# Last experts: tokens picked on TensorE by a one-hot product in place of row gathers

**Trace summary.** The page is one execution under the profiler, slowest core; times in us unless marked ns, Lnnn a source line. Parts: engine busy times, 40 slices in busy tenths (PEclk is TensorE's granted clock), DMA queues, the critical chain, the costliest instruction groups (busy, mean ns, idle before and its releaser), DMA issues.

```text
span 1989.8 us, 20545 instructions
## 1 busy us (share of the span) xinstructions
PE 1812.1 (91%) x8838; PEld 868.6 (44%) x8838; DVE 632.1 (32%) x1173; ACT 268.9 (14%) x490; POOL 59.9 (3%) x72
## 2 busy tenths in 40 slices
PE   8998999989999989999999999888888888888886
PEld 4777787542343354577554333222222222232222
DVE  7884453352122347964231111111110111111012
ACT  1251100210000045031020000000000000000001
POOL 0000000032110010000000000000000000000000
PEclk9999999989999999999989999999999999999999
DMA  8411325268999932123558999999999999999996
GB/s 230 143 43 43 127 85 225 91 228 345 421 423 420 374 102 86 42 69 138 229 198 339 404 426 428 427 427 428 428 428 427 429 427 428 428 427 429 428 427 274
DMA packets 88160, 593.04 MB, mean 298 GB/s; under 512 B 24832, under 2 KB 26240, under 8 KB 56832
## 3 DMA queue, kind: packets, MB, share of 16 engines
q1 hardware_dynamic: 79360, 563.24, 69.2%
q0 software_dynamic: 4544, 14.68, 2.1%
q10 hardware_dynamic: 4160, 13.75, 1.7%
HBM read 579.06 MB, written 12.59 MB: 297 GB/s over the span
## 4 chain that ended last, share of the span: by engine, by line
PE 60%; DMA 32%; DVE 5%; issue 2%; ACT 1%; another core or an unknown queue 0%; SPq 0%; POOL 0%; ACTq 0%; DVEq 0%
PE ps L253 23%; DMA AR<-in_w_up 18%; PE ps L1392 12%; DMA AR<-in_w_down 9%; PE ps L2575 7%; PE ps L2601 6%; DMA ring<-in_w_up 4%; PE ps L2214 3%; PE ps L827 3%; PE ps L2109 1%; PE ps L267 1%; PE ps L741 1%; PE ps L2556 1%; DMA AR<-in_xT 0%; PE ps L2100 0%
## 5 line engine op out<-in xcount | busy, mean ns | idle before, releaser
L2715 DVE TENSOR_TENSOR XT<-XT,ps 128x512 f32<-128x512 f32 x128 | 82.0, 684 | 784.8 <-PE ps L2556 784.8
L253 PE MATMUL ps<-AR,ring 128*128 128x256 f32 (+1 forms) x904 | 279.4, 462 | 7.6 <-DVE AR L1074 5.1
L2575 PE MATMUL ps<-ring,AR 128*64 128x512 f32 x1008 | 229.1, 597 | 46.6 <-DMA ring<-in_w_up 30.8
L2575 PE MATMUL ps<-AR 128*64 128x512 f32 x1040 | 235.8, 597 | 31.2 <-DMA AR<-in_w_up 25.6
L1392 PE MATMUL ps<-ring,AR 128*32 128x512 f32 x1536 | 253.5, 594 | 6.1 <-issue 2.7
L253 PEld LDWEIGHTS ps<-AR,ring 128*128 128x128 f32 x904 | 172.5, 192 | 104.6 <-issue 79.9
L2575 PEld LDWEIGHTS ps<-ring,AR 128*64 128x64 f32 x1008 | 69.1, 136 | 199.0 <-issue 113.6
L2575 PEld LDWEIGHTS ps<-AR 128*64 128x64 f32 x1040 | 71.7, 136 | 191.6 <-issue 121.0
L253 PE MATMUL ps<-AR 128*128 128x256 f32 (+6 forms) x600 | 123.2, 353 | 7.4 <-DVE AR L1219 2.9
L1392 PE MATMUL ps<-AR 128*32 128x512 f32 x768 | 126.7, 599 | 0.1
L1392 PEld LDWEIGHTS ps<-ring,AR 128*32 128x32 f32 x1536 | 77.7, 110 | 108.5 <-issue 101.7
(11 more groups left out here) (383 smaller groups left out, 1460.9 us busy)
## 6 DMA issues: line engine op xcount, KB each, us to landing
AR<-in_w_gate SPq DMA_DIRECT2D x33, 2048.0 KB, 35.2
AR<-in_w_down SPq DMA_DIRECT2D x33, 2048.0 KB, 35.4
ring<-in_w_up SPq DMA_DIRECT2D x32, 2048.0 KB, 35.3
AR<-in_w_up SPq DMA_DIRECT2D x32, 2048.0 KB, 35.4
ring<-in_w_gate SPq DMA_DIRECT2D x31, 2048.0 KB, 8.9
ring<-in_w_down SPq DMA_DIRECT2D x31, 2048.0 KB, 36.6
ring<-in_exp_w_gate SPq DMA_DIRECT2D x15, 2048.0 KB, 9.9
ring<-in_w_in SPq DMA_DIRECT2D x14, 2048.0 KB, 8.5
```

The lines of the kernel that those rows point to most:

```text
L253: x = PE.matmul(ps, l, r, start=i == 0, stop=i == len(pairs) - 1)
L2575: x = PE.matmul(GU[2 * m + f // 2][64 * (f % 2):64 * (f % 2) + 64, :], XS[n // 2 % 2][:, k * P + 64 * b:k * P + 64 * b + 64], w[:, kk_, f ...
L2715: DV.tensor_tensor(XK[:, o:o + T], XK[:, o:o + T], co_bank(i)[:, :], ALU.add).then_inc(d_co, 1)
```

**Timings so far.**

| | before |
|---|---|
| timed, median of 3 | 1980.29 us |
| profiled execution, span | 1989.8 us |
| TensorE matmul busy | 1812.1 us (91%) |
| VectorE busy | 632.1 us (32%) |
| ScalarE busy | 268.9 us (14%) |
| moved by DMA | 593.04 MB, mean 298 GB/s |
| 1100 to 1900 us: moved | 425 to 429 GB/s in each window read |
| 1600 to 1900 us: TensorE busy, granted clock, DMA share | 253.59 us of 300, 0.98, 1.01 |
| indirect gathers (software queue), whole kernel | 14.68 MB, 2.1% of 16 engines |

**Task.**

```python
def expert_choice_ffn(h, w_router, w_gate, w_up, w_down):
    bn, seq, dm = h.shape                                   # 1, 512, 1024
    cap = CAPACITY_FACTOR * seq // N_EXPERTS                # 2 * 512 // 16 = 64
    probs = jax.nn.softmax(jnp.einsum('bld,de->ble', h, w_router).astype(jnp.float32), axis=-1)
    scores = jnp.transpose(probs, (0, 2, 1))
    gate, idx = lax.top_k(scores, cap)
    xs = jax.vmap(lambda hb, ib: hb[ib])(h, idx)            # 16 x 64 rows
    a = jnp.einsum('becd,edf->becf', xs, w_gate)            # 1024 -> 2048
    u = jnp.einsum('becd,edf->becf', xs, w_up)
    y = jnp.einsum('becf,efd->becd', jax.nn.silu(a) * u, w_down)
    y = (y * gate[..., None]).astype(h.dtype)
    seg = (idx + (jnp.arange(bn, dtype=jnp.int32) * seq)[:, None, None]).reshape(-1)
    out = jax.ops.segment_sum(y.reshape(-1, dm), seg, num_segments=bn * seq)
    return out.reshape(bn, seq, dm)
...
        h2 = rms_norm_2(x, norm2_g[l])
        x = x + expert_choice_ffn(h2, w_router[l], w_gate[l], w_up[l], w_down[l]).astype(x.dtype)
    return rms_norm_2(x, final_g)
```

**Change tried.** The top-64 search of each expert keeps only the values, from which the smallest chosen value of each expert is made (a threshold). Comparing all scores with it marks the chosen tokens (and ties, which fill what is left in order); products with a triangular and an all-ones matrix in bf16 count the marks, which gives each token its place 1 to 64 in the expert, or none. From the places VectorE makes a 512 x 64 one-hot matrix per expert (`sel`, scaled by the token's inverse norm), and TensorE multiplies x with it: 8 groups of columns times 4 token tiles, 32 products per expert with 64 columns each (`rows`), accumulated in PSUM; VectorE multiplies by the gain (`gained`). The scatter matrix of an expert is made the same way (`gates`) and transposed by TensorE, four 128 x 128 tiles per expert. The store of normalized tokens to `H2E`, the eight gathers and their transposes are gone. As x must stay unchanged until the last pick, the results are summed apart (`YS`) and added at expert 14. Since this takes a buffer's room, the ring has seven buffers instead of eight, and the eleven first loads go to buffers in another order.

```diff
-        L0 = X0 + (NX + 1) * CH + 72
-        once = {4: AR[:, X0 + NX * CH:X0 + (NX + 1) * CH], 5: AR[:, KT * T:2 * KT * T], 10: AR[:, L0:L0 + CH]}
+        once = {4: AR[:, X0 + NX * CH:X0 + (NX + 1) * CH], 5: AR[:, KT * T:2 * KT * T], 10: AR[:, ARN - CH:ARN]}
         n0, n1 = at["eg0"], n_ec + 2
         slot = [0, 1, 2, 0, 1, 2, 0, 1, 0, 2, 1, 0, 2, 1]
         slot += [(3, 0, 4, 2, 1, 5)[i % 6] for i in range(at["2v"] - n0)]
 
         slot += [3, 0, 2, 3, 0, 2, 0, 1, 3, 2, 0, 1]
-        slot += [3, 2, 6, 7, 8, 0, 4, 5, 1, 9, 10]
-        slot += [(3, 2, 6, 7, 8, 0, 1, 9)[i % 8] for i in range(len(loads) - n_ec - 11)]
+        slot += [3, 2, 6, 7, 8, 4, 10, 0, 5, 1, 9]
+        slot += [(3, 2, 6, 7, 8, 0, 1)[i % 7] for i in range(len(loads) - n_ec - 11)]
...
-                if a >= 2:
-                    AC.wait_ge(s_h2d, 64 + 16 * a)
-                act_turn(Q2, a, XF2, tb("x", 2 * a), HK[a % 2], ss)
-                AC.wait_ge(Q2.tv, Q2.t + 3 * a + 3)
-                if a == 3:
-                    AC.wait_ge(a_ch, ach.n)
-                    AC.activation(jd, eps, ACT.Exp).then_inc(a_ch, ach())
-                AC.dma_start(H2E[a * P:(a + 1) * P, :], HK[a % 2]).then_inc(s_h2d, 16)
+                act_turn(Q2, a, XF2, tb("x", 2 * a), JK, ss)
+            AC.wait_ge(a_ch, ach.n)
+            AC.activation(jd, eps, ACT.Exp).then_inc(a_ch, ach())
...
-            DV.wait_ge(s_pn, 32)
+            DV.tensor_scalar(tri2, cc("iota128"), cc("tok2")[:, 0:1], None, ALU.is_ge)
+            DV.memset(one2, 1.0).then_inc(s_dv, dv())
             for a in range(4):
                 for i in (2 * a, 2 * a + 1):
                     DV.wait_ge(b_o, i + 1)
                     DV.tensor_tensor(XT[:, sl(i)], XT[:, sl(i)], tb("o", i), ALU.add).then_inc(Q2.x, 1)
-                dve_turn(Q2, a, XF2, tb("x", 2 * a + 1), ss, HK[a % 2], gn)
+                dve_turn(Q2, a, XF2, tb("x", 2 * a + 1), ss)
...
+        YS = AR[:, 0:KT * T]
...
+        JK = area(D)
+        XS = [JK[:, 512 * i:512 * i + 512].rearrange("p (k s) -> p k s", k=8) for i in range(2)]
+        SEL = [area(256).rearrange("p (a s) -> p a s", a=4) for _ in range(2)]
+        GS = area(512).rearrange("p (a h s) -> p a h s", a=4, h=2)
...
         def pe_choice():
             PE.wait_ge(s_cv, V2_PR)
-            for a in range(4):
-                x = PE.transpose(Y5[1 - a // 2][0:16, sl(a % 2, P)], lg[:, a, :], ident)
+            for i in range(2):
+                x = PE.transpose(Y5[1][0:48, sl(i, P)], lg[:, 16 * i:16 * i + 48], ident)
             x.then_inc(s_cp, 1)
-            idle_products(DN, 14)
-            PE.wait_ge(s_cv, V2_IF)
-            for h in range(2):
-                x = PE.matmul(bank[3][64 * h:64 * h + 64, 0:8], ixf[0:16, 0:64], ident[0:16, h:16:2], start=True, stop=True,
-                              tile_position=(0, 64 * h), skip_group_check=True)
+            idle_products(DN, 9)
+            PE.wait_ge(s_cv, V2_TH)
+            PE.transpose(bank[3][:, 0:16], last_[0:16, 0:1].to_broadcast([16, P]), ident[0:16, 0:16]).then_inc(s_cp, 1)
+            idle_products(DN, 1)
+            PE.wait_ge(s_cv, V2_MK)
+            pos = bank[2][:, 0:128].rearrange("p (a n) -> p a n", a=4)
+            for t in range(4):
+                PE.matmul(pos[:, t, :], tri2, marks[:, t, :], start=t == 0, stop=False, skip_group_check=True)
+                if t < 3:
+                    PE.matmul(pos[:, t + 1:4, :], one2, marks[:, t:t + 1, :].to_broadcast([P, 3 - t, 32]), start=False,
+                              stop=False, skip_group_check=True)
+                x = PE.matmul(pos[:, :, 16:32], one2, marks[:, t:t + 1, 0:16].to_broadcast([P, 4, 16]), start=False,
+                              stop=t == 3, skip_group_check=True)
             x.then_inc(s_cp, 1)
-            for h in range(2):
-                for c, l in ((0, ixf), (16, gat)):
-                    x = PE.matmul(bank[2][64 * h:64 * h + 64, c:c + 16], l[0:16, 0:64], ident[0:16, 0:16], start=True,
-                                  stop=True, tile_position=(0, 64 * h), skip_group_check=True)
-            x.then_inc(s_cp, 1)
-            def rows(j):
-                PE.wait_ge(s_xe[j % 2], 16 * (j // 2 + 1))
-                for h in range(2):
-                    if j:
-                        if h == 0:
-                            PE.wait_ge(a_hb, 4 * j - 4 if j > 1 else 2)
-                        PE.wait_ge(a_xs, 2 * j + h)
-                    transposes(xs_bank(j, h), [XG2[j % 2][:, 256 * c + k:256 * c + 256:2] for c in (2 * h, 2 * h + 1) for k in range(2)])\
-                        .then_inc(e_tx, 1)
+            def rows(e):
+                PE.wait_ge(d_sel, e + 1)
+                for k in range(KT):
+                    c = 256 * (k // 2) + k % 2
+                    b = CO[1][:, 64 * k - 256:64 * k - 192] if e == 0 and k > 3 else TR[:, 64 * k:64 * k + 64]
+                    x = matmuls(b, [(XT[:, a * D + c:a * D + c + 255:2], SEL[e % 2][:, a, :]) for a in range(4)])
+                    if e == 0 and k == 3:
+                        x.then_inc(e_tx, 1)
+                x.then_inc(e_tx, 1)
...
-            PE.wait_ge(s_cv, V2_ID)
-            idle_products(DN, 7)
             rows(0)
             for n in range(16):
                 b = n % 2
                         w, s, v = weights(f"{name}{n}.{c}", 2)
                         PE.wait_ge(s, v)
                         if c == 0 and m == 0:
-                            PE.wait_ge(a_xs, 2 * (n // 2) + 2)
+                            PE.wait_ge(d_xs, gone(n) if n else 1)
                             if n:
                                 PE.wait_ge(d_he, 2 * n)
+                        elif n == 0 and c == 2 and m == 0:
+                            PE.wait_ge(d_xs, 2)
                         for kk_ in range(2):
                             k = 2 * c + kk_
                             for f in range(4):
                                 x = PE.matmul(GU[2 * m + f // 2][64 * (f % 2):64 * (f % 2) + 64, :],
-                                              XS[n // 2 % 2][:, k * P + 64 * b:k * P + 64 * b + 64],
+                                              XS[b][:, k, :],
                                               w[:, kk_, f * 512:(f + 1) * 512], start=k == 0, stop=k == 7,
                                               tile_position=(0, 64 * (f % 2)), skip_group_check=True)
                         x.then_inc(e_gu, 1)
                     if n:
                         combine(n - 1, c)
-                    if c == 1 and (n == 1 or b == 0 and 0 < n < 14):
-                        rows(n // 2 + 1)
+                    if c == 1 and n < 15:
+                        PE.wait_ge(*((d_ge, n) if n else (d_xs, 1)))
+                        rows(n + 1)
                 for f in range(2):
                     PE.wait_ge(d_he, 2 * n + f + 1)
                     if f == 0:
-                        PE.wait_ge(a_xs, 2 * min(n // 2 + 2, 8) if n else 2)
+                        PE.wait_ge(*((d_xs, gone(n + 1)) if n < 15 else (d_ge, n)))
                     elif n:
                         PE.wait_ge(d_co, 8 * n)
                     transposes(HB[f], [cHE[b][:, f * T + s:f * T + T:4] for s in range(4)]).then_inc(e_ht, 1)
                             x = PE.matmul(DN[64 * h:64 * h + 64, :], cHB[b][:, k, :], w[:, kk_, h * 512:(h + 1) * 512],
                                           start=k == 0, stop=k == 15, tile_position=(0, 64 * h), skip_group_check=True)
                     x.then_inc(e_dn, 1)
+                    if c == 0:
+                        PE.wait_ge(d_gs, n + 1)
+                        transposes(TR, [GS[:, a, :, :].rearrange("p h s -> p (h s)") for a in range(4)]).then_inc(e_gt, 1)
...
-            def rows(j):
-                for h in range(2):
-                    AC.wait_ge(e_tx, 2 * j + h + 1)
-                    if h == 0 and j >= 2:
-                        AC.wait_ge(e_gu, 8 * (2 * j - 2))
-                    AC.activation(XS[j % 2][:, sl(h)], xs_bank(j, h)[:, :], ACT.Copy).then_inc(a_xs, 1)
-            rows(0)
...
-            src = scr
+            src = Y5[1]
             for n in range(8):
                 g8 = gat[0:48, sl(n, 8)]
                 DV.max(g8, src[0:48, 0:256]).then_inc(s_dv, dv())
                 DV.wait_ge(s_dv, dv.n)
-                DV.max_index(ixu[0:48, sl(n, 8)].bitcast(U32), g8, src[0:48, 0:256]).then_inc(s_dv, dv())
                 if n < 7:
-                    DV.match_replace(wk[0:48, 0:256], g8, src[0:48, 0:256], -1.0).then_inc(s_dv, dv())
-                DV.wait_ge(s_dv, dv.n)
+                    op(DV.match_replace(wk[0:48, 0:256], g8, src[0:48, 0:256], -1.0))
                 src = wk
 
...
+            ga_, gb_ = gat[0:16, :], gatb[0:16, :]
+            op(DV.tensor_copy(gb_, gat[32:48, ::-1]))
+            op(DV.tensor_tensor(ga_, ga_, gb_, ALU.max))
+            DV.tensor_reduce(last_[0:16, :], ga_, AX.X, ALU.min).then_inc(s_cv, 1)
+            DV.wait_ge(s_cp, P2_TH)
```

(181 more changed lines are left out.)

10 lines of the change are left out of this document (removed).

**Outcome.** Slower: a run takes 0.78% more time than it did.

The changed kernel took 1997.93 us (median of 7 runs, 1994.06 to 2001.26) against 1981.26 us before, a ratio of 1.0078 with a 95% interval of 1.0065 to 1.0092. It is 0.8% slower. A second set of runs gave 1.0063 (1.0042 to 1.0085).

A forecast was written before the change was run, and what follows sets the result against it. DMA's weight loads were taken to set the end: 174 loads of 4.95 us from near 1110 end at 1972, putting the end 1 us later than before, plus 3 to 5 us for stalls: 1985 us, range 1967 to 2003.

The forecast's parts named there:

- what the change saves: Expert stage: eight index searches of 0.48 us, 6.5 us of idle products, and later gathers, 7 us of DMA time, fall away.
- DMA idle for about 16 us: First expert: with a pick inside, four buffers used once and seven in the ring, loads wait for buffers about 16 us.
- the conditions under which the prediction would have had the kernel faster: Pick cheaper than 7.4 us or ring never blocking, DMA running through from the first freed buffer: about 1969 us; faster 0.30.
- The prediction's sum: Each expert on TensorE: 49.6 us plus 7.9 for a pick and four transposes, 57.5 us, just under DMA's 59.4.
- a row of products at full clock: Price of each pick's 64 instructions: nearest form, 64 instructions with 127 columns, ran in 7.3 us; 7.4 us expected.
- experts that begin about 4 us sooner than before: Start of the expert stage: experts start near 1056 us instead of 1060.2.
- the sum: Expert stage: load into the buffer freed by the first expert's last chunk starts near 1110; 174 loads of 4.95 us end at 1972.
- 3 to 5 us for stalls: Expert stage: allowance of 3 to 5 us for stalls where TensorE and DMA are this even.
- the weight load sets this rate: Pick products on TensorE: the weight load was expected to set the instruction rate, giving 7.4 us per pick.

**Why the prediction was right in its way and too small in its size.**

**The main cause.** The change makes DMA stand still during the first experts, and the weights, at 427 to 428 GB/s, set the end, so this time is never won back. From the scaling of the router's logits (the first VectorE step of the expert choice) to the end of the span the profile has 954.2 us before and 968.5 after. In the first 160 us of it DMA moved 62.7 MB before and 50.4 after: 12.3 MB less, 29 us at that rate. Up to the last landing it had 386 MB to move instead of 393 (4.19 MB of the difference are the gathers), which gives back about 16 us; about 13 us of loss are left, against 14.4 measured. Filling TensorE's pause ahead of the first pick and giving the ring its eighth buffer again, with every pick and transpose left in, brought the time from 1.0063 of before (1996.86 us) to 1.0016 (1986.86 us, same chip), and the stretch from the scaling to the end from 965.5 and 968.5 us, in its two profiles, down to 954.6, where it was before (954.2). The DMA page of the Trainium skill ("DMA: Bandwidth & Descriptors", section Specifications) gives a fabric ceiling of 435 GB/s; the trace's 427 to 428 GB/s are 98% of it and stay below it.

**Right: DMA waits for buffers in the first expert, and that eats up what the change saves.** The prediction said that a pick inside the first expert, four buffers that serve only once and seven in the ring would leave DMA idle for about 16 us. The trace shows it: after 1071.65 us the loads are issued at 1082.91, 1093.21, 1105.68 and 1112.55 us, though each takes only 4.9 us, and from the first load into a reused buffer (1061.35 us) to the end of the first expert (1112.55) the DMA share is 0.73, 14 us idle. Cutting the two picks made inside the first two experts to a quarter brought 8.5 us in the profile (1987.97 us timed, a ratio of 1.0018); an eighth buffer in the ring brought 4.0 us (1994.18 us, 1.0043). Of the conditions under which the prediction would have had the kernel faster, a pick cheaper than 7.4 us or a ring that never blocks, neither came about.

**Right: TensorE's added work in the later experts is hidden.** The prediction's sum had 57.5 us per expert on TensorE against 59.4 of DMA; the trace has 58.03 against 58.9. With ten late picks cut to a quarter, about 58 us of TensorE's work, the kernel took 1995.68 us (a ratio of 1.0045, which is 4 to 7 us less than the changed kernel), and the profiled stretch, 967.5 us, lies between the two of the changed kernel.

**Wrong: the size of the first pick.** The prediction took 7.4 us for a pick, from a row of products at full clock, and used it for the first one too. Later picks take 7.68 us; the first took 12.81. TensorE had stood for 1.7 us waiting for the first one-hot matrix (its idle time before the pick), after thin work for the threshold and the counts, and from 1045 to 1055 us the granted clock was 0.50 to 0.52, the lower of its two levels (1.2 of 2.4 GHz). The Trainium skill's page "TensorE: Matmul & The Clock Gate" says in Part 1 that the throttled state is the default and that activity lifts it; the trace agrees in so far as the clock is 0.52 right behind the thinly fed stretch (busy 1.34 us of the 3 from 1042 to 1045) and 1.00 throughout where that stretch was filled. With one more idle product ahead of the threshold and three in the pause the clock stayed at 1.00, the pick took 7.47 us, and the kernel 1993.15 us, a ratio of 1.0038 (7.5 us less in the profile).

**So the start was not earlier.** The prediction expected experts that begin about 4 us sooner than before, 20 us after the scaling of the logits. They began 26.3 us after it, 1.7 us later than before (24.6): the search saved its index passes, and the cold pick took that back. The first products of the first expert were slowed too (15.01 us for the 64 instructions that take 13.88 when warm), and it ended 82.3 us after the scaling where the sum had 74.4. With the idle products added it began 21.3 us after the scaling and ended 74.4 us after it, the sum's own figure, so what the sum lacked at the start is the price of the lower clock.

**The rest held.** From the end of the first expert to the end of the span the sum had 880 us and 3 to 5 us for stalls; the trace has 886.2 (968.5 less 82.3), with a DMA share of 0.96 from 1112.55 to 1200 us and 1.01 from there to 1950. Of the distance between the predicted 1985 and the measured 1997.93 us, 8 us are thus the start, above all the clock, and 1 to 3 us the stalls. The remainder lies ahead of the expert choice or in the spread: from an unchanged stretch of the mixer to the logits the profiles take between 280.7 and 284.1 us.

**What is open.** How much of the gap is owed to the new order of the first eleven buffers, two of the once-only ones now coming earlier, was not tried by itself; where they lie depends on which memory is free by then. Which of the added idle products keeps the clock up was not tried apart either. And with both repairs DMA still moves 6.7 MB less than before in the first 160 us (56.0 against 62.7); it only draws level because there is less to move. Whether that time can be won too, no run shows.

**What to carry to other kernels.**

When a stream of weights sets the end, ask of a change first what it does to the moment at which the first buffers come back, and to the number of buffers: a microsecond there is a microsecond at the end, while tens of microseconds of work beside saturated loads may cost next to nothing. A chain of waits that runs almost wholly through one engine doesn't show that this engine is the limit; look at the DMA share beside it. And a price read from a warm row doesn't hold for the first products after a pause of TensorE.

**What the runs showed of the hardware.**

After a pause of 1.7 us behind thin work TensorE's granted clock, 1.00 up to 1045 us, was 0.52, 0.50 and 0.62 in the three stretches of 5 us that follow, although the engine was busy without a break in them. The 64 instructions of a pick took 12.81 us there, 0.20 us each, and 7.68 us, 0.12 us each, at full clock. In the run with the early picks cut, in which the clock was 0.50 from 1040 to 1055 us, the first pick took 13.57 us, still less than twice as long. The float32 products with 64 columns were not cheaper than those with 127: 0.12 us per instruction (7.68 us for 64) against 0.114 (7.3 us for 64). That the weight load sets this rate, as the prediction expected, no run shows. And one core alone moved 427 to 428 GB/s of weights from 1200 to 1950 us, with loads of 2 MB from one queue.
